# Up stage of a Strassen-style MLP: loads of the up weights issued from SyncE, and order and buffers around it

### What does this kernel compute?

```python
h = rms_norm_2(x, norm_mlp[l])
x = x + jnp.square(jax.nn.relu(h @ w_up[l])) @ w_down[l]
return rms_norm_2(x, norm_final)      # D_MODEL = 1024, D_FF = 4096, SEQ = 1024
```

### Which lines change?

The load of up tiles moves from ScalarE's list to SyncE's, between the stores; the stores are put in another order; VectorE forms s1 to s3 of the next pair ahead of `form_t`; ScalarE copies p5 one place earlier and u2 ahead of the cast it followed; and the end of the up stage is written in another order, with other buffers for `dT[2]`, `d_raw` and `down_w`. `up_tile` is written out in `up_weights`.

```diff
-        T_SLOTS = (1, 5, 7, 2)
-        dT = [HT[x] for x in T_SLOTS]
+        dT = [HT[x] for x in (1, 5, 6, 2)]
...
-        d_raw = [tile_at(f"d_raw{i}", at, [P, 2 * KT, P])
-                 for i, at in enumerate((HA0 + 32 * KB, HA0 + 40 * KB, HB0 + 32 * KB))]
+        d_raw = [tile_at(f"d_raw{i}", HB0 + (16 + 8 * i) * KB, [P, 2 * KT, P]) for i in range(3)]
...
-                  for i, ats in enumerate(((D0, D0 + 4 * KB), (WH1, WL1), (WL0, WR1)))]
+                  for i, ats in enumerate(((D0, D0 + 4 * KB), (WL0, WL1), (WR1, WH1)))]
...
             def down_weights(i):
...
                 if i < 2:
-                    sp.wait_ge(S["up_done"], UP_AT[(UP_PAIRS - 1, 6)] + 1)
+                    sp.wait_ge(S["up_done"], UP_AT[(UP_PAIRS - 1, 7)] + 1)
...
-            for i in range(1, UP_PAIRS - 1):
-                store_two(i - 1)
-                store_five(i - 1)
-            t_piece(0)
-            t_piece(1)
-            store_two(UP_PAIRS - 2)
-            down_weights(0)
-            down_weights(1)
-            t_piece(2)
-            t_piece(3)
+            for i in range(UP_PAIRS - 1):
+                if i > 0:
+                    sp.wait_ge(S["up_split"], UP_AT[(i - 1, 4)] + 1)
+                    up_weights(i + 1)
+                store_two(i)
+                if i > 0:
+                    store_five(i - 1)
             store_five(UP_PAIRS - 2)
+            for k in range(4):
+                t_piece(k)
+            for i in range(3):
+                down_weights(i)
             store_two(UP_PAIRS - 1)
-            down_weights(2)
             store_five(UP_PAIRS - 1)
...
             for i in range(1, UP_PAIRS):
                 s = UP_AT[(i, 1)]
-                if i < UP_PAIRS - 1:
-                    act.wait_ge(S["up_split"], UP_AT[(i - 1, 4)] + 1)
-                    for t in range(2):
-                        act.dma_start(a_raw[(i + 1) % 2][t][:, :, :], up_tile(i + 1, t)) \
-                            .then_inc(S[f"a_loaded{(i + 1) % 2}"], 16)
...
                 if i < UP_PAIRS - 1:
+                    keep_p5(i)
                     round_up(s + 7)
+                    keep_u2(i)
+                    round_up(s + 8)
+                    round_up(s + 9)
+                else:
+                    keep_u2(i)
                     keep_p5(i)
+                    round_up(s + 7)
                     round_up(s + 8)
-                    keep_u2(i)
-                    round_up(s + 9)
-                    squared(b11, i, "r11")
+                squared(b11, i, "r11")
...
             def round_item(i):
...
-                    act.wait_ge(S["up_done"], UP_AT[(UP_PAIRS - 1, (7, 4)[i - 1])] + 1)
+                    act.wait_ge(S["up_done"], UP_AT[(UP_PAIRS - 1, 2 + i)] + 1)
...
-            last = UP_PAIRS - 1
-            s = UP_AT[(last, 1)]
-            round_up(s + 7)
-            keep_u2(last)
-            round_up(s + 8)
             round_piece(0)
-            keep_p5(last)
             round_piece(1)
             round_item(0)
-            squared(b11, last, "r11")
             round_piece(2)
-            squared(b22, last, "r22")
+            squared(b22, UP_PAIRS - 1, "r22")
             round_piece(3)
-            round_item(1)
-            squared(b12, last, "r12")
-            squared(b21, last, "r21")
+            squared(b12, UP_PAIRS - 1, "r12")
+            squared(b21, UP_PAIRS - 1, "r21")
             for i in range(LAST):
-                if i > 1:
+                if i > 0:
                     round_item(i)
...
                 c12_c21(i - 1)
-                form_t(i - 1)
                 if i < UP_PAIRS - 1:
                     form_s1(i + 1)
                     form_s2_s3(i + 1)
-                    c11(i)
+                form_t(i - 1)
+                c11(i)
...
             split_piece(0)
             split_piece(1)
-            c11(UP_PAIRS - 1)
             c22(UP_PAIRS - 1)
```

More of the change, by code:

```diff
@@ L408, in build @@
         u_dram = nc.dram_tensor("u_dram", (7, FF_CHUNKS, P, KH, HALF), F32, kind="Internal").ap()
-        def up_tile(i, t):
-            c, b = divmod(i, KH)
-            return w[MLP_AT + 2 * KT * c + b + KH * t]
         def up_source(s):
@@ L553, in up_weights @@
             def up_weights(i):
+                c, b = divmod(i, KH)
                 for t in range(2):
-                    sp.dma_start(a_raw[i % 2][t][:, :, :], up_tile(i, t)).then_inc(S[f"a_loaded{i % 2}"], 16)
+                    sp.dma_start(a_raw[i % 2][t][:, :, :], w[MLP_AT + 2 * KT * c + b + KH * t]) \
+                        .then_inc(S[f"a_loaded{i % 2}"], 16)
             def store_u(i, x, tile):
@@ L1952, in round_piece @@
                 if t < 4:
-                    act.wait_ge(S["up_done"], UP_AT[(UP_PAIRS - 1, T_SLOTS[t])] + 1)
+                    x = (1, 5, 6, 2)[t]
+                    act.wait_ge(S["up_done"], UP_AT[(UP_PAIRS - 1, x)] + 1)
                 else:
```

### What did one profiled run look like?

How to read it: one execution, slowest core, us unless ns; L and a number is a source line. 1 busy time by engine, 2 the same in 40 slices (tenths; PEclk the granted TensorE clock), 3 DMA queues, 4 the chain that set the end, 5 groups by cost and what they waited for, 6 DMA issues and landing times. The chain is left out here.

```text
span 2639.9 us, 31649 instructions
## 1 busy us (share of the span) xinstructions
PE 2456.8 (93%) x11542; PEld 1888.6 (72%) x11542; DVE 1557.2 (59%) x2025; ACT 1038.4 (39%) x1623; POOL 950.0 (36%) x533
## 2 busy tenths in 40 slices
PE   7999669999999999999799999999898999899996
PEld 5877438777676776766577777788676888688785
DVE  6999963445446454454554554445567767536774
ACT  5555451224444444354332332312344444433343
POOL 2888843222222222212122221222234555454443
PEclk9999869999999999999899999999999999999998
DMA  3111111111111111111011211122124656776763
GB/s 125 49 41 47 48 48 48 66 46 47 41 37 37 37 37 30 38 39 41 21 56 48 51 45 35 52 72 64 33 103 121 164 134 159 196 274 229 256 240 108
DMA packets 107619, 221.97 MB, mean 84 GB/s; under 512 B 41960, under 2 KB 44904, under 8 KB 107496
## 3 DMA queue, kind: packets, MB, share of 16 engines
q1 hardware_dynamic: 62784, 184.82, 21.8%
q10 hardware_dynamic: 44712, 35.44, 5.2%
HBM read 176.05 MB, written 37.88 MB: 81 GB/s over the span
## 5 line engine op out<-in xcount | busy, mean ns | idle before, releaser
L674 POOL CAST w_hi<-w_raw 128x1024 fp32r<-128x1024 f32 x98 | 104.0, 1061 | 1191.8 <-PE ps_A L770 563.6
L667 POOL TENSOR_TENSOR w_lo<-w_raw,w_hi 128x1024 fp32r<-128x1024 f32 x124 | 309.7, 2498 | 55.3 <-ACT w_hi L1344 47.5
L770 PE MATMUL ps_A<-HA_hi,w_hi 128*128 128x512 f32 x704 | 236.4, 417 | 47.2 <-POOL HA_lo L716 21.2
L735 POOL TENSOR_TENSOR down_w_lo<-d_raw,down_w_hi 128x512 fp32r<-128x512 f32 x112 | 164.4, 1492 | 178.3 <-ACT down_w_hi L1973 178.3
L770 PE MATMUL ps_A<-HA_lo,w_hi 128*128 128x512 f32 x704 | 222.2, 397 | 0.0
L770 PE MATMUL ps_A<-HA_hi,w_lo 128*128 128x512 f32 x704 | 221.5, 396 | 0.0
L770 PEld LDWEIGHTS ps_A<-HA_hi,w_hi 128*128 128x128 f32 x704 | 128.5, 192 | 86.6 <-issue 48.0
L770 PE MATMUL ps_B<-HA_hi,w_hi 128*128 128x512 f32 x576 | 186.3, 405 | 3.6 <-DVE G L2098 3.3
L770 PE MATMUL ps_B<-HA_lo,w_hi 128*128 128x512 f32 x576 | 178.1, 390 | 0.0
L770 PE MATMUL ps_B<-HA_hi,w_lo 128*128 128x512 f32 x576 | 177.8, 390 | 0.0
L770 PEld LDWEIGHTS ps_A<-HA_lo,w_hi 128*128 128x128 f32 x704 | 135.2, 192 | 29.6
(11 more groups left out here) (442 smaller groups left out, 5899.2 us busy)
## 6 DMA issues: line engine op xcount, KB each, us to landing
w_raw<-w_dram SPq DMA_DIRECT2D x124, 512.0 KB, 3.3
d_raw<-w_dram SPq DMA_DIRECT2D x64, 512.0 KB, 4.8
t_raw<-u_dram SPq DMA_DIRECT2D x56, 512.0 KB, 6.5
a_raw<-w_dram ACTq DMA_DIRECT2D x28, 512.0 KB, 5.7
u_dram<-b SPq DMA_DIRECT2D x56, 256.0 KB, 4.1
u_dram<-t SPq DMA_DIRECT2D x48, 256.0 KB, 5.8
d_raw<-w_dram SPq DMA_DIRECT2D x32, 256.0 KB, 3.1
X<-x_dram SPq DMA_DIRECT2D x8, 512.0 KB, 8.0
```

The costliest lines, as they stand in the source:

```text
L667: pool.tensor_tensor(w_lo[q][:, :, :], w_raw[q][:, :, :], w_hi[q][:, :, :].bitcast(F32), ALU.subtract).then_inc(S[f"w_ready{q}"], 1)
L674: pool.tensor_copy(w_hi[q][:, :, :], w_raw[q][:, :, :]).then_inc(S["w_rounded"], 1)
L735: pool.tensor_tensor(lo[:, :, :], d_raw[i % 3][:, down_parts(x), :], hi[:, :, :].bitcast(F32), ALU.subtract).then_inc(S["down_split"], 1)
L770: op = pe.matmul(AB[b][:, cols], wt[:, w0 + k, :], act[:, k, cols], start=(first and k == ks[0] and step == 0), stop=(last and k == ks[-1] ...
```

### How fast was the old version?

| | us |
|---|---|
| median of 3 runs | 2639.39 |
| lowest to highest | 2638.25 to 2641.82 |
| the profiled execution | 2641.82 |
| its span in the trace | 2639.9 |
| mean granted TensorE clock | 0.974 of full |

### What was expected?

TensorE, busy 93% of the span, was taken to bound the kernel. Ring 70.6 us plus hand-over 11.0 gave +81.6 us on 2641.82, forecast 2721 us from the median; range 2672 to 2756.

### What happened to the run time?

The kernel now needs 3.0% more time.

| | before | after |
|---|---|---|
| median, four runs each, side by side | 2638.95 | 2719.66 (2717.21 to 2722.67) |
| ratio after / before | | 1.0304 [1.0286, 1.0322] |
| span of the profiled execution | 2639.9 | 2721.4 |
| mean granted TensorE clock | 0.974 | 0.965 |

A forecast was written before the change was run, and what follows sets the result against it.

The forecast's parts named there:

- The ring: Up stage: chain from one up-tile load's landing to the next sets the pace, 25.0 us a pair against TensorE's 19.15; 83%.
- The first half: Up stage: from a load's landing through VectorE's sums, c11 and c22 to the square of b22, 11.7 us (11.1 to 12.3).
- The second: Up stage: from the square of b22 through seven stores to the next load's landing, 13.3 us (12.3 to 15.3).
- (14,7): Up product 7 of pair 14, at 2256.6 before; forecast 70.6 us late after 12 rings of 5.85 each.
- (2,7): Up product 7 of pair 2, first held by a load behind a whole bunch of stores; forecast 0.4 us late.
- The loads come in time: Rival, up stage: landing at most 7.4 us after the square, ring and TensorE tie, only the hand-over is left: 2650 us; 9%.
- The clock: Rival, up stage: TensorE's idling lowers its clock; no price if 2.8 us a pair, some 2855 us if it stays low; 5%.
- the sign: Up stage: TensorE idle 5 to 7 us once a pair ahead of product (i,7), period 24 to 27 us.
- The hand-over: From up to down products: t pieces and down weights land later behind the stores, +11.0 us (8 to 13).
- A: Landing of up tiles 15, from which the hand-over's steps are counted; (14,7) starts at A + 1.2.
- the chain of casts, rests and sums: Hand-over: ScalarE's and VectorE's work from the down weights' landing to t of pair 15, 10.6 us, ready at A + 45.6.
- the order of the queues: Up stage: loads get no turn until the stores are through; landing after 13 to 15.3 us, sum +80 to +106.

The follow-up runs named there:

- E1: Changed kernel with one edit undone, the up-tile loads issued by ScalarE again where they stood before: 2649.45 us, ratio 1.0034 to the kernel before.
- E2: Changed kernel with the up-tile load still on SyncE but ahead of the stores and their wait for the square of b22: 2648.38 us, ratio 1.0035.
- E3: Changed kernel with VectorE's old order alone, `form_t` ahead of s1 to s3, the load left behind the stores: 2673.18 us, ratio 1.012.
- E5: Changed kernel with the up-tile load moved ahead of the last two of the seven stores, still behind the square: 2683.44 us, ratio 1.016.
- E4: Kernel before, with the up-tile load issued by SyncE ahead of `store_two(i-1)` instead of by ScalarE: 2637.73 us, ratio 0.9991.
- E6: E2's kernel with `c22(15)` and its relu formed on VectorE ahead of the rests of pieces 0 and 1: 2649.64 us, ratio 1.0034.
- E8: E2's kernel with pieces 0 and 1 of t issued ahead of the five stores of pair 14: 2647.53 us, ratio 1.0021.

### Why the prediction came out right, and where it did not

**The ring: right in its parts.** The first half, landing to square, was reckoned at 11.7 us (11.1 to 12.3) and took 11.1 in every pair. The second was reckoned at 13.3 (12.3 to 15.3). In the thirteen pairs it was 13.1 to 14.7 us; over the twelve rings the period less 11.1 leaves 13.6. The period is (2325.09 - 2028.99) / 12 = 24.68 us against 25.0, and (14,7) came 68.5 us late against 70.6. By the parts that is less close: the twelve rings made 66.3 us where 70.2 were reckoned, and (2,7) was 2.2 us late already instead of 0.4, for the most part because the stage began late in this execution (the matmul at 1982.95 before is at 1985.56). E1 and E2 open the ring and give back 70 and 71 us. E3 shortens one half by the 4 us of `form_t` and gives back 46, E5 the other half and gives back 36. E4 shows the load on SyncE to cost nothing where the ring is open.

**"The loads come in time": fell.** 8.1 us is not far above the 7.4 this rival needed from the square to the landing, but it is counted from the load's own issue. That comes 3.8 us behind the square (2213.96 against 2210.13), and in that pair the load landed 9.9 us later, 13.7 in all.

**The clock: the cheap case, as reckoned, but the sign was misread.** In eleven of the thirteen pairs a stretch at a granted 0.50, that is 1.2 of 2.4 GHz, begins during the idling or within 1.5 us behind it. It lasts 3.4 us in seven pairs and 6.8 in four; the longer form is the one in the lines above, from 2198.90 to 2205.70, 1.4 us of it idle. The 5.4 us of work in it cost 2.7 us more than at 1.00, close to the 2.8 reckoned, and this fits in the time TensorE would have stood idle. So the period stays the ring's. But the idle time that the trace shows ahead of (i,7) is then 2.15 to 4.41 us in twelve of the thirteen pairs and 6.02 in the last, not 5 to 7: I had reckoned the clock's 2.8 us among the rivals and still named the whole 5.9 us as the sign. The Trainium skill ("TensorE: Matmul & The Clock Gate", oscillation in real kernels) describes such a kernel, and the trace agrees with the pattern in eleven pairs of thirteen; here it cost nothing, since TensorE was not what set the pace.

**The hand-over: mis-sized, 13.7 us for 11.0 (8 to 13).** From (14,7) to the restart it was 2389.68 - 2325.09 = 64.6 us, against 50.9. By the steps: t of pair 14 at A + 19.0 (18 reckoned), the first down weight's cast at A + 35.6 (35), t of pair 15 at A + 48.5 (45.6), from there 17.4 us (17.5). So most of the miss is one term, the chain of casts, rests and sums between the weights and t of pair 15: 12.8 us where 10.6 were reckoned. VectorE's rows of it:

```profile
2361.57 3.40 DVE L2855 TENSOR_TENSOR ht_lo<-t_raw,ht_hi 128x1024 fp32r<-128x1024 f32 x2 [1.20 <-ACT ht_hi L1953]
...
2368.33 1.66 DVE L2763 TENSOR_TENSOR t<-b,t 128x512 f32<-128x512 f32 x1
2369.92 1.77 DVE L2764 TENSOR_TENSOR b<-b,b 128x512 f32<-128x512 f32 x1
```

I had taken one piece's rest at 1.23 us and four sums at 0.7 each, from the shortest rows. Two rests took 3.40 and the four sums 4.69. GpSimd makes the rests of the down weights from 2360.15 to 2362.76 and from 2368.16 to 2371.14, just beside these. For the first half of the ring I had left room for the long form; here I had not. The 2.7 us more than reckoned here and the 2.1 less up to (14,7), which are themselves 3.9 less in the rings and 1.8 more at (2,7), nearly cancel. That the sum, 82.2 against 81.6, came out within 1 us is luck; that it came out within some 5 us is not. The prediction's paragraph on the order of the queues has small slips too: landings after 13 to 15.3 us give +78 to +108 by its own terms, not +80 to +106.

**Where the new wait stands: wrong.** I expected it between the last up and the first down product. It stands ahead of the last up product: (15,4) waits for `c22(15)`, which VectorE has behind the rests of pieces 0 and 1, which wait for their landing. The prediction lets all ten products run to A + 29.2 before TensorE waits, and so passed over that line of the list. The size is little changed by it, since E6 shows the two places to hide each other.

**Not foreseen: ScalarE's copy of p5** waits 77 us in all for the stores of pair i-2. In the changed kernel these land ahead of the load, and the wait lies beside the ring; in E5, where they land behind it, it is what (i,7) waits for.

**What stays open.** How the last 9 to 10 us divide. TensorE's idle time at the hand-over is 12.60 us before and 20.41 in E2. Counted from (14,7), the down products go on after 50.9 us before and 61.8 in E2. All of the difference lies ahead of t of pair 15, which is ready after 33.4 us before and 44.5 in E2; from there it is 17.5 and 17.3. The place of `c22(15)` accounts for none of it by itself (E6), that of two pieces for 2 us by the trace (E8). The down weights' place behind the stores, the new slots of `dT`, `d_raw` and `down_w`, and the moved `round_item(1)` were not tried alone.

### What carries over to other kernels?

On an engine that issues in order, a transfer's place is set by what the engine waits for ahead of it, not by its queue. Before moving a load, follow the chain from its landing through its users back to the wait that it now stands behind: if it comes round, the longer of its length and the bottleneck's period is the time of every pass. Here taking the load out from behind the square opened the ring (E1, E2), and shortening either half shortened every pass (E3, E5). A wait that goes may be the cover of the next one, so look at what is late behind it before counting it as a gain.

### What did the hardware show that I had not expected?

- VectorE beside GpSimd. In the pair shown GpSimd makes three rests without a gap from 2224.64 to 2229.84, each in 1.73 to 1.82 us, and in that time VectorE's sums of 128x512 take 1.65 to 1.78 us; right behind it they take 0.68 again. Not every operation pays: a sum that reads PSUM took 0.69 at 2235.22 with GpSimd busy again, and in E3 `s3` took 1.79 but the relus 1.08. That GpSimd is the cause was not tried by itself.
- A bunch of seven stores of 256 KB and two loads of 512 KB behind them is through 13.1 to 14.7 us after its first issue, in thirteen pairs. With the loads ahead of the last two stores they land in 10.5 us, and all of it is through in 12.3 (E5).
